# Norm rows by a broadcast column, four up units per k-tile, seven split slots, and the last head's gates behind V

## The edit

- Split slots: 4 in place of 3 up to the end of the first MLP, then 4 + 3 = 7. The late raw ring is 5 new slots plus the 4 old ones (9 as before). The places at which ScalarE and VectorE split a unit are chosen anew.
- Last head: gate 2 is computed half before and half after the column sums, gate 3 after the row of factors; the first two output tiles advance together over the four k-tiles. Filler matmuls there are dropped.
- Row of factors: three matmuls of a broadcast column against the identity in place of VectorE's three scaled identities and one matmul.
- First MLP: four up units (three before) advance together as k-tiles of the input arrive, for six k-tiles (five before); the first k-tile starts on its high part.
- Pre-norms: the squares are kept in `y` and added by VectorE after the last k-tile, where GpSimd added them two at a time in between. Three of the four units of the first query job come before the column sums of the second pre-norm.
- GpSimd forms no low parts and no sums of the norms any more; VectorE does both.

```diff
-RAW, WS = 4, 3
-LATE = 9
-WARM_START, WARM_SUM, WARM_COL, WARM_ROW = 14, 6, 3, 8
-WARM_HEAD, WARM_MIX, WARM_TURN, WARM_TOKENS = 4, 6, 6, 12
+RAW, WS = 4, 4
+LATE_RAW, LATE_WS = 5, 3
+WARM_START, WARM_SUM, WARM_COL, WARM_ROW = 14, 2, 2, 8
+WARM_TURN, WARM_TOKENS = 6, 12
...
-    for f in range(3):
+    for f in range(5):
         job(("UP", f), ("UP", f))
     job(("N1", "col"))
-    job(("UP", 3), ("UP", 3))
+    job(("UP", 5), ("UP", 5))
     job(("N1", "row"))
-    for f in range(4, FB):
+    for f in range(6, FB):
         job(("UP", f), ("UP", f))
...
+    job(("N2", "col"))
+    attn_queries(0)
+    job(("N2", "row"))
+    attn_queries(1)
...
+INSIDE = [("UP", 3), ("UP", 4), ("AV", 1), ("AQ", 0, 0)]
...
+          **{("AO", b): (("AQ", b // 2), True) for b in range(4)},
+          **{("AO", b): (("QT", 1), True) for b in range(4, 7)},
+          **{("UP1", 0, c): (("AO", 1), True) for c in range(4, 7)}}
...
-    GPSIMD_UNITS = [U["AQ", 0, 1], U["AQ", 1, 1]]
-    POOL_PAIRS = KT - 4
+    GPSIMD_UNITS = []
...
     def unit(u, cols):
-        return cut(w_cut, u % WS, cols)
+        d = (u - FIRST_LATE) % (LATE_WS + WS)
+        if u >= FIRST_LATE and d < LATE_WS:
+            return cut(w_cut_late, d, cols)
+        return cut(w_cut, u % WS if u < FIRST_LATE else d - LATE_WS, cols)
...
-            for g in ("y1", "x1", "x2"):
-                for i in range(1, (POOL_PAIRS if g == "y1" else sq_groups[g,][1]) + 1):
...
-                    pool.tensor_tensor(acc[:, :], first, sq[:, i % 2, :], ALU.add).then_inc(sq_used, 1)
...
-            def row_factors(n, norm):
-
-                keep_warm(n, WARM_COL if norm in ("N1post", "N2post") else 0)
-                pe.wait_ge(diag_ready, NORMS[norm] + 1)
-                pe.matmul(bank(n)[:, 0:WIN], ones[:, :], diag[:, :, :].rearrange("p b t -> p (b t)"), start=True,
-                          stop=True).then_inc(job_done, 1)
+            def row_factors(n, norm, col, warm=0):
+
+                start(n)
+                if warm:
+                    keep_warm(n, warm)
+                pe.wait_ge(factor_ready, NORMS[norm] + 1)
+                for b in range(3):
+                    mm = pe.matmul(bank(n)[:, part(b)], col[:, b:b + 1].to_broadcast([P, P]), ident[:, :], start=True, stop=True)
+                mm.then_inc(job_done, 1)
...
+            def first_outputs(n, h):
...
+                for dt in range(3):
+                    pe.wait_ge(mix_ready, 4 * h + dt + 1)
+                    for k in range(2):
+                        mm3(bank(n + k)[:, 0:WIN], unit(u, part(2 * dt + k)), cut(mix, dt), dt == 0, False)
...
             def hidden(n, f):
                 if f == 0:
-                    project_together(TOGETHER[0], 0, 5)
+                    project_together(TOGETHER[0], 1, 6, ("UP", 3))
...
+                    if k == 1:
+                        unit_rest(U[INSIDE[2 * e - 2]])
+
+                dve.wait_ge(xs_ready, KT * e)
+                step(dve.tensor_tensor(y[:, 0:4, :], y[:, 0:4, :], y[:, 4:8, :], ALU.add))
+                unit_rest(U[INSIDE[2 * e - 1]])
+                step(dve.tensor_tensor(y[:, 0:2, :], y[:, 0:2, :], y[:, 2:4, :], ALU.add))
+                dve.tensor_tensor(acc[:, :], y[:, 0, :], y[:, 1, :], ALU.add).then_inc(xs_summed, 1)
...
-    nc = bacc.Bacc("TRN2", target_bir_lowering=False, num_devices=CORES)
+    nc = bacc.Bacc("TRN2", target_bir_lowering=False, num_devices=CORES, dynamic_dma_scratch_size=SCRATCH)
```

More of the change, by code:

```diff
@@ L86, in schedule @@
                 gate(h, 1)
-        gate(h, 3 if first else 2)
+        if more:
+            gate(h, 3 if first else 2)
         for c in range(KT):
@@ L104, in schedule @@
         else:
+            gate(h, 2)
+        job(("R", "row", h))
+        if not more:
             gate(h, 3)
-        job(("R", "row", h))
         if more:
@@ L192, with early_unit, raw_slot @@
 U = {name: u for u, name in enumerate(UNITS)}
-TOGETHER = [[("UP", 0), ("UP", 1), ("UP", 2)], [("AK", 0), ("AK", 1)]]
-CUT_AT = {("Q", 0, 1): (None, False),
-          ("G", 0, 0): (None, False),
+TOGETHER = [[("UP", f) for f in range(WS)], [("AK", 0), ("AK", 1)]]
+FIRST_LATE = U["AQ", 0, 0]
+assert FIRST_LATE == U["AK", 0] + WS == U["AK", 0] + RAW
+def early_unit(slot):
+    return next(u for u in range(FIRST_LATE - WS, FIRST_LATE) if u % WS == slot)
+def raw_slot(u):
+    return u % RAW if u < FIRST_LATE else RAW + (u - FIRST_LATE) % (LATE_RAW + RAW)
@@ new lines, in raw_round, with raw_before, cut_before @@
+def raw_round(u):
+    return u // RAW + 1 if u < FIRST_LATE else (u - FIRST_LATE) // (LATE_RAW + RAW) + 1
+def raw_before(u):
+    d = u - FIRST_LATE
+    if d < 0:
+        return u - RAW if u >= RAW else None
+    if d >= LATE_RAW + RAW:
+        return u - LATE_RAW - RAW
+    return early_unit(d - LATE_RAW) if d >= LATE_RAW else None
+def cut_before(u):
+    d = u - FIRST_LATE
+    if d < 0:
+        return u - WS if u >= WS else None
+    if d >= LATE_WS + WS:
+        return u - LATE_WS - WS
+    return early_unit(d - LATE_WS) if d >= LATE_WS else None
@@ L209 @@
[L209 to L215, removed]
+          ("V", 0, 3): (("V", 0, 1), False),
+          ("UP", 3): (("O", RH - 1, 7), True), ("UP", 4): (("N1post", "row"), True),
@@ L405, in build @@
         elif name[:2] == ("R", "row"):
-            for dt in range(4):
+            for dt in range(4 if name[2] + 1 < RH else 3):
                 rounded["mix", name[2], dt] = len(rounded) + 1
+        elif name == ("G", RH - 1, 3):
+            rounded["mix", RH - 1, 3] = len(rounded) + 1
         elif name in (("N1post", "row"), ("N2post", "row")):
@@ L446, in await_cut, with cut_places, cuts @@
             eng.wait_ge(unit_cut, u + 1 - too)
-    LATER = {("X", 0, 0): (("S", 0, 2), True), ("X", 0, 1): (("S", 0, 5), True), ("UP", 1): (("O", RH - 1, 5), True)}
-    def cuts(n, later={}):
-        before, behind = [], []
+    def cut_places(later={}):
+        places, last = {}, (0, False)
         for u in range(WS, len(UNITS)):
[L455 to L459, removed]
-    def slot_free(eng, u):
[L463 to L466, removed]
+            v = cut_before(u)
+            midway = v in READ_MIDWAY
+            job = JOBS[(FIRST_JOB if midway else LAST_JOB)[v]] if v is not None else ("DOWN", KT - 1)
+            at_job, after = (CUT_AT | later).get(UNITS[u], (job, not midway))
+            if at_job is not None:
+                last = max(last, (TAKEN.index(JOB[at_job]), after))
+                places.setdefault(last, []).append(u)
+        return places
+    def cuts(n, places):
+        at_job = TAKEN.index(n)
+        return places.get((at_job, False), []), places.get((at_job, True), [])
+    def slot_free(eng, u):
+        v = cut_before(u)
+        if v in READ_MIDWAY:
+            eng.wait_ge(unit_read, READ_MIDWAY.index(v) + 1)
+        elif v is not None:
+            job_ended(eng, LAST_JOB[v])
+        elif u >= FIRST_LATE:
+            job_ended(eng, JOB["DOWN", KT - 1])
     def h_piece(piece, k):
@@ L492, in load @@
             def load(u):
-                before = u - RAW if u < FIRST_LATE else u - LATE if u >= FIRST_LATE + LATE else None
-                if before is None:
+                before = raw_before(u)
+                if before is not None:
+                    await_cut(sp, before)
+                elif u >= FIRST_LATE:
                     job_ended(sp, JOB["DOWN", KT - 1])
-                elif before >= 0:
-                    await_cut(sp, before)
                 name = UNITS[u]
@@ L611, in block, with first_block @@
                         mm.then_inc(job_done, 1)
+                def first_block():
+                    hi, lo = cut(hT, 0)
+                    own = [n for n in ns if n != late]
+                    pe.wait_ge(hi_done, rounded[f"N{e}post", 0])
+                    for n in own:
+                        u, = READS[n]
+                        unit_ready(u)
+                        w_hi, w_lo = unit(u, part(0))
+                        pe.matmul(bank(n)[:, 0:WIN], w_hi, hi, start=True, stop=False)
+                        pe.matmul(bank(n)[:, 0:WIN], w_lo, hi, start=False, stop=False)
+                    pe.wait_ge(h_ready, KT * (e - 1) + 1)
+                    for n in own:
+                        u, = READS[n]
+                        pe.matmul(bank(n)[:, 0:WIN], unit(u, part(0))[0], lo, start=False, stop=False)
                 for k in range(until):
-                    pe.wait_ge(h_ready, ready + k + 1)
+                    if k == 0:
+                        first_block()
+                    else:
+                        pe.wait_ge(h_ready, KT * (e - 1) + k + 1)
                     for n in ns:
-                        block(n, k)
+                        if k and (n != late or k > 1):
+                            block(n, k)
                     if beside:
                         beside(k)
+                    if k == 1 and late is not None:
+                        block(late, 0)
```

(154 more changed lines are left out.)

87 lines of the change are left out of this document (40 added, 47 removed), and 10 rows, old and new, of the table CUT_AT.

## What the kernel has to compute

```python
for layer in range(DEPTH):                       # DEPTH = 2
    h = rms_norm(x, g_pre_mix[layer])
    h = retention_mixer(h, ...) if layer == 0 else windowed_gqa_mixer(h, ...)
    x = x + rms_norm(h, g_post_mix[layer])
    h = squared_relu_mlp(rms_norm(x, g_pre_mlp[layer]), w_up[layer], w_down[layer])
    x = x + rms_norm(h, g_post_mlp[layer])
# retention, 4 heads: q, k (256 wide), v, g (512 wide) = h @ w_in; out = (silu(g) * rms(o)) @ w_out
# attention, 16 query and 4 key heads of 64, |t - s| <= 128, ALiBi, a sink logit per head
# x: 1024 tokens x 1024, float32; w_up: 1024 x 4096, w_down: 4096 x 1024
```

## Where the time went without the edit

| | |
|---|---|
| time, median of 3 | 1011.07 us (1010.53 to 1011.24) |
| span of the profiled execution, slowest core (core 2) | 1008.8 us |
| its PE, DVE, ACT, POOL busy | 976.0, 586.8, 481.5, 60.8 us |
| HBM read | 137.59 MB |
| chain that ended last, by engine | PE 82%, DVE 10%, DMA 3%, ACT 3% |
| largest single line of it outside PE | DVE w_cut_lo 3% |

### Its profile

The page is one execution under the profiler, slowest core; times in us unless marked ns, Lnnn a source line. Parts: engine busy times, 40 slices in busy tenths (PEclk is TensorE's granted clock), DMA queues, the critical chain, the costliest instruction groups (busy, mean ns, idle before and its releaser), DMA issues.

```text
span 1008.8 us, 13553 instructions; the slowest of 8 cores (1003.4 to 1008.8 us)
## 1 busy us (share of the span) xinstructions
PE 976.0 (97%) x5486; PEld 934.4 (93%) x5486; DVE 586.8 (58%) x825; ACT 481.5 (48%) x683; POOL 60.8 (6%) x48
## 2 busy tenths in 40 slices
PE   7899999999999999999998999999999989999997
PEld 7899999999999999999997999999999987777776
DVE  5665454555536555464458655553333377977887
ACT  6745442444524445243344544442222246777775
POOL 0310000000000000000013000000000032112100
PEclk9899999999999999999989999999999989998999
DMA  8333433244232342226421344344333386059995
GB/s 271 129 102 105 130 100 105 64 126 125 84 105 66 127 136 89 86 74 198 126 84 42 125 134 129 131 129 126 125 125 126 105 258 203 28 168 289 314 323 200
DMA packets 37934, 139.00 MB, mean 138 GB/s; under 512 B 4720, under 2 KB 4848, under 8 KB 37360
## 3 DMA queue, kind: packets, MB, share of 16 engines
q1 hardware_dynamic: 37584, 137.59, 43.1%
q10 hardware_dynamic: 288, 0.54, 0.2%
HBM read 137.59 MB, written 0.52 MB: 137 GB/s over the span
## 4 chain that ended last, share of the span: by engine, by line
PE 82%; DVE 10%; DMA 3%; ACT 3%; issue 1%; SPq 1%; DVEq 0%; ACTq 0%
PE bank L580 27%; PE bank L582 26%; PE bank L581 26%; DVE w_cut_lo L1172 3%; DMA w_raw<-in_w_units 2%; DVE hT_lo L1173 1%; DVE x_res L1330 1%; DMA w_late<-in_w_units 1%; ACT w_cut_hi L914 1%; PE bank L650 1%; DVE y L1325 1%; PE bank L597 1%; ACT s_t L1075 1%; PE bank L666 1%; DVE s_t L1398 0%
## 5 line engine op out<-in xcount | busy, mean ns | idle before, releaser
L1172 DVE TENSOR_TENSOR w_cut_lo<-w_raw,w_cut_hi 128x1024 fp32r<-128x1024 f32 x164 | 201.8, 1232 | 187.7 <-ACT w_cut_hi L914 187.2
L914 ACT ACTIVATE w_cut_hi<-w_raw 128x1024 fp32r<-128x1024 f32 x164 | 172.3, 1052 | 122.1 <-PE bank L582 112.2
L1172 DVE TENSOR_TENSOR w_cut_lo<-w_late,w_cut_hi 128x1024 fp32r<-128x1024 f32 x78 | 98.3, 1272 | 24.2 <-ACT w_cut_hi L914 24.0
L580 PE MATMUL bank<-hT_hi,w_cut_hi 128*128 128x384 f32 x272 | 93.5, 344 | 6.5 <-DVE hT_lo L1173 6.5
L914 ACT ACTIVATE w_cut_hi<-w_late 128x1024 fp32r<-128x1024 f32 x80 | 84.6, 1063 | 27.6 <-PE bank L582 26.6
L580 PE MATMUL bank<-h_win_hi,w_cut_hi 128*128 128x384 f32 x256 | 89.2, 349 | 5.1 <-DVE kT_lo L1172 3.9
L581 PE MATMUL bank<-hT_lo,w_cut_hi 128*128 128x384 f32 x272 | 92.2, 339 | 0.0
L582 PE MATMUL bank<-hT_hi,w_cut_lo 128*128 128x384 f32 x272 | 92.2, 339 | 0.0
L582 PE MATMUL bank<-h_win_hi,w_cut_lo 128*128 128x384 f32 x256 | 87.4, 341 | 0.0
L581 PE MATMUL bank<-h_win_lo,w_cut_hi 128*128 128x384 f32 x256 | 87.4, 341 | 0.0
L580 PE MATMUL bank<-aT_hi,w_cut_hi 128*128 128x384 f32 x256 | 86.3, 337 | 0.1
(11 more groups left out here) (208 smaller groups left out, 2129.7 us busy)
## 6 DMA issues: line engine op xcount, KB each, us to landing
w_raw<-in_w_units SPq DMA_DIRECT2D x132, 512.0 KB, 3.7
w_late<-in_w_units SPq DMA_DIRECT2D x80, 512.0 KB, 6.9
w_raw<-in_x_units SPq DMA_DIRECT2D x32, 512.0 KB, 3.5
x_rest_in<-in_x_rest SPq DMA_DIRECT2D x2, 1280.0 KB, 13.8
y<-in_x_win SPq DMA_DIRECT2D x4, 384.0 KB, 7.4
dist<-in_dist SPq DMA_DIRECT2D x1, 1536.0 KB, 20.1
x_res<-in_x_win SPq DMA_DIRECT2D x1, 1536.0 KB, 10.2
q_scale<-in_q_scale SPq DMA_DIRECT2D x1, 512.0 KB, 12.1
```

Source lines behind the costliest of these rows:

```text
L580: pe.matmul(dst, stat[0], mov[0], start=first, stop=False)
L914: act.activation(w_cut[0][:, u % WS, :], raw(u), ACT.Copy).then_inc(unit_hi, 1)
L1172: return dve.tensor_tensor(dst, src, hi.bitcast(f32), ALU.subtract)
```

## On the chip

The kernel now needs 1.3% more time.

The changed kernel takes 1024.33 us (median of 4) against 1010.80 us for the kernel before: a ratio of 1.013 with a 95% interval of 1.0114 to 1.0146. It is slower by 13 us, where 997 us had been forecast. The profiled execution has a span of 1021.3 us on its slowest core, again core 2, which makes the two traces easy to lay side by side. Some executions were disturbed (the cores of one die or of both at a lower clock, and the time longer); the ratios leave those out, and the last two experiments, where nearly all were disturbed, are read from stretches of undisturbed cores alone. Differences in us between the changed kernel and an experiment are differences of medians from two sessions, in which the kernel before took 1010.80 and 1011.63 us; the ratios would give differences two to three us larger, so where that matters the stretches of the traces decide.

The account below looks back on a forecast made before the run. PE was taken to run without a gap over most of the span, so only four places could gain: 1011 - 2.5 - 8 - 4 = 996.5 us, said as 997, with 989 to 1006 us holding it 8 times in 10.

Parts of the forecast that it names:

- about 2.5 us less: Last head's norm: gates 2 and 3 replace ten filler matmuls and fill PE's 1.7 us idle, saving about 2.5 us.
- the slow case: Attention: VectorE's three early splits and GpSimd's parts delay softmax some 4 us, row waits cost 4 us: 1015 us; slower 0.07.
- 8 us together: Two post-norms: without GpSimd's adds VectorE finishes some 3 us earlier and new work fills PE's gaps; net about 4 us each.
- my 2 us: Pre-norm row right before the job reusing UP 0's bank: PE waits about 2 us, counted against the post-norm gain.
- The last MLP: Saturated DMA: four more split slots let four more units be read in the idle stretch, up to 6 us, 4 counted.
- the 0.07 it was given: Whole kernel: chance given to being slower by over 0.2%, against 0.88 for faster and 0.05 for within 0.2%.

Follow-up runs that it names:

- the last two experiments: Changed kernel with the first pre-norm's two jobs one up unit earlier: alone, 1036.88 us, no ratio; with the other three edits too, no ratio, shortest execution 1005.6 us.

## Looking back

### Why the prediction was wrong

The forecast was 997 us; the kernel took 1024.3. The main cause is the work that was moved out of, or put into, places where VectorE and ScalarE were the ones being waited for: the changed kernel with gate 2 of the last head (and ScalarE's table load behind it) ahead of the token mixing again took 1017.2 us, with three splits of output units moved behind the attention products 1020.5 us, with four adds of squares given back to GpSimd 1022.1 us, and with all three 1011.7 us, level with the kernel before (ratio 0.9974, 0.9932 to 1.0015). The three undo 12.6 of the 13.5 us. The largest is gate 2, with 7 us. They explain the loss but not the missing gain: with all three undone the kernel is still 15 us above the forecast, because the post-norms did not give their 8 us and the last head gave nothing.

**The last head's norm: "about 2.5 us less".** Wrong, and the step that failed is the one that took gate 2 for free filler. I looked at where it goes and not at where it comes from. Before, its 4.1 us of matmuls stood between the last scores and the first token mixing, while VectorE and ScalarE rounded those scores. Taken away, PE waits 5.5 us at that seam on the low part of the last scores, of which some 1.5 us come from the load of ScalarE's Sqrt table, which moved ahead of that rounding with the gate. The granted clock drops to the lower of its two levels, 0.50, for the first 4 us behind the gap, in which PE issues 13 matmuls where the kernel before issues 25: about 2 us more. At its new place it filled a gap of 1.6 us and shortened the wait at the end of the output stage by 1.5 us. With gate 2 put back, the stretch from head 2's row to the first post-norm took 143.4 us in place of 150.0. The Trainium skill, page "TensorE: Matmul & The Clock Gate", section "Why this matters for your kernels", advises against idle gaps between bursts of matmuls; this trace agrees, with the clock at 1.00 before a gap of 5.5 us and at 0.50 behind it.

**What the forecast did not contain: adds of squares in the output stage.** The sum counted the leaving of GpSimd as a gain alone; only the slow case named its parts as a load on VectorE. The last head's output stage had its adds on GpSimd too, and there VectorE and ScalarE hand every tile to each other. With the adds on VectorE, a round of two tiles takes 5.3 us for 4.1 us of matmuls, and PE waits 4.2 us on the last add. With the four adds back on GpSimd that wait was 1.6 us and the stretch 2.4 us shorter. Together with gate 2 this turns 2.5 us less into 8.6 us more for the stretch from head 2's row to the first post-norm.

**The post-norms: "8 us together", for VectorE some 3 us sooner at each without GpSimd's adds, less about 2 us of waiting for the row of the pre-norm.** The mechanism is right and the size is not: on the slowest core the two stretches lost 1.5 us and gained 1.5 us, and as medians over the eight cores they lost 0.5 and gained 2.8 us. The traces bear out that GpSimd's adds slowed VectorE, though putting back the adds of the pre-norms alone was not tried: an update of the residual that began 0.07 us behind a GpSimd add of 1.02 us took 1.36 us before, and all take 0.60 to 0.62 us now. The eight k-tiles take VectorE 13.9 us in place of 16.4, with the split of a unit (1.22 us) now among them. The Trainium skill, page "SBUF — State Buffer", section "SBUF: two separate sides", says that VectorE, when both its inputs lie in SBUF, and GpSimd share one pair of ports that is held for a whole instruction; the trace agrees, by the 1.36 us beside the add and the 0.61 us without one. From the row of the first post-norm to the column sums behind the up units the kernel before takes 21.5 us with three units; the kernel after takes 25.8 us with five, which is 17.6 us when 8.2 us for two units are taken off: 3.9 us gained. But 1.9 us of it are lost ahead, since the sums and the row of the post-norm now run at a clock of 0.54 behind PE's wait of 4.2 us: they take 4.6 us from sums to row in place of 2.8, and on a core where the clock stayed 1.00 there, in the run with four adds given back to GpSimd, they took 2.5 us. And the row of the pre-norm costs more than my 2 us: PE waits 3.3 us, since ahead of the hidden tile ScalarE copies the row and splits a unit (1.06 us), and VectorE forms its low part (1.23 us). With the row one unit earlier the stretch between the two post-norms was 3.9 us shorter, which confirms that wait. The second post-norm, which gained, has a wait of the same 3.3 us inside it.

**The last MLP: "4 us".** Here the forecast is nearly right: from its first matmul to the end it takes 102.7 us in place of 106.2, 3.5 us less, and the chain no longer stands on a transfer of 10.6 us. The step behind it came out smaller: the forecast had four more units read ahead, and the queue that reads the weights moved 27.05 MB in the last MLP in place of 28.33, which is 2.4 units of 0.52 MB fewer, or 3.8 us at 339 GB/s. But 1.3 us had been lost just ahead of it, where splits stand before the normed input on VectorE and PE waits 3.4 us. How much of the 3.5 us the seven slots gave by themselves was not tried; that the figure came close is therefore in part luck.

**The way to a slower kernel: "three output units split ahead of the scores, the softmax some 4 us later, the row waits 4 us, 1015 us".** Its parts happened, with 5.2 us at the softmax and two row waits of 3.3 us, and a slower kernel should have had far more than the 0.07 it was given, for which the prediction names no reason. But it did not hold the largest loss, gate 2, and the kernel came out 9 us above it. A latency chain in which PE has nothing else to do pays for every split in front of it: moved back, the three splits saved 5.2 us and cost 1.2 us later. About 2 us of the 5.2 are not the splits' own length: the first of them was followed up only 3.3 us after its start, in place of 1.2, with a GpSimd product running beside it.

### What to carry to other kernels

When a job is moved to fill a gap, price its old place first: find what the other engines did behind its back, and how long that takes. Work that is "the same in any order" is cheap only where the engine is limited by its sum; ahead of a chain that passes from engine to engine it costs its full length. Look also at what travels with a job: here a table load of 1.28 us moved with the gate, to the front of the chain that PE waited for. And when jobs share banks in turn, count how many lie between a tile and the factor that frees it: one unit of 4.1 us more between them took away a wait of 3.3 us, for a new one of 0.8 us.

### What the runs showed of the hardware

A PE gap of 5.5 us costs more than itself: in the first 4.0 us behind it the granted clock was 0.50 and 13 matmuls were issued, where the kernel before had 1.00 and 25. The sums and the row of the first post-norm, behind 4.2 us without matmuls, ran at 0.54 over the 8.8 us from 537.2 to 546.0. Elementwise work of VectorE with both inputs in SBUF came out longer beside work of GpSimd on SBUF: a split that takes 1.21 us alone was followed up only 3.3 us after its start when a product of 2.39 us on GpSimd had started 0.1 us before it, and a residual update took 1.36 us in place of 0.61 beside an add. An operation of VectorE with one input in PSUM did not: the low part of 128 x 512 queries took 0.69 us in the middle of a GpSimd product of 2.37 us (from 866.93 us, kernel after) and 0.68 us when it began 0.5 us ahead of that product.
